# Attention's row maxima: two one-bank buffers and two reductions against one two-bank buffer and one reduction

**Profile.** The page is one execution under the profiler, slowest core; times in us unless marked ns, Lnnn a source line. Parts: engine busy times, 40 slices in busy tenths (PEclk is TensorE's granted clock), DMA queues, the critical chain, the costliest instruction groups (busy, mean ns, idle before and its releaser), DMA issues. The chain is left out here.

```text
span 3412.9 us, 46378 instructions
## 1 busy us (share of the span) xinstructions
PE 3222.1 (94%) x17548; PEld 2763.4 (81%) x17548; DVE 1990.6 (58%) x2792; ACT 1713.4 (50%) x2472; POOL 1407.5 (41%) x916
## 2 busy tenths in 40 slices
PE   7979979999999999999899997997999979999899
PEld 7978857777777777777589996786888859999787
DVE  5638868888888888888553333444333334333432
ACT  4526647777777777777654443003232234544200
POOL 2238858999999999999710000000111000000000
PEclk9989979999999999999899998998999989999899
DMA  8958972323232233331142224886222243222565
GB/s 298 340 197 317 346 263 59 69 65 70 64 59 52 49 66 69 66 69 26 59 186 92 106 90 144 229 228 212 95 95 97 85 148 139 91 93 81 172 191 155
DMA packets 380334, 454.87 MB, mean 133 GB/s; under 512 B 51800, under 2 KB 317400, under 8 KB 367824
## 3 DMA queue, kind: packets, MB, share of 16 engines
q1 hardware_dynamic: 380112, 451.91, 42.8%
HBM read 262.07 MB, written 189.64 MB: 132 GB/s over the span
## 5 line engine op out<-in xcount | busy, mean ns | idle before, releaser
L1331 POOL TENSOR_TENSOR at_acc<-at_acc,at_ph 128x1024 f32<-128x1024 f32 x288 | 691.4, 2401 | 64.4 <-ACT at_ph L1255 48.9
L1376 DVE TENSOR_TENSOR at_pl<-at_sc,at_ph 128x1024 fp32r<-128x1024 f32 x408 | 499.0, 1223 | 127.0 <-ACT at_sc L1256 122.7
L1255 ACT ACTIVATE at_ph<-at_sc 128x1024 fp32r<-128x1024 f32 x408 | 418.5, 1026 | 291.9 <-PE at_sc L1175 283.4
L1364 DVE TENSOR_REDUCE at_mx<-at_mxp 128x1 f32<-128x512 f32 x816 | 521.6, 680 | 36.3 <-PE at_mxp L1186 36.1
L1256 ACT ACTIVATE at_sc<-at_sc 128x1024 f32<-128x1024 f32 x408 | 416.0, 1020 | 0.0
L171 PE MATMUL gm_gate<-gm_h,gm_g_hi 128*128 128x256 f32 x1280 | 367.9, 287 | 6.4 <-DVE gm_g_lo L160 6.4
L172 PE MATMUL gm_gate<-gm_h,gm_g_hi 128*128 128x256 f32 x1280 | 362.2, 283 | 0.0
L173 PE MATMUL gm_gate<-gm_h,gm_g_lo 128*128 128x256 f32 x1280 | 362.1, 283 | 0.0
L1200 PE MATMUL at_o_hi<-at_ph,at_v 128*128 128x512 f32 x816 | 323.4, 396 | 0.1
L1202 PE MATMUL at_o_lo<-at_pl,at_v 128*97 128x512 f32 x816 | 322.4, 395 | 0.0
L1692 POOL TENSOR_TENSOR gm_rstd<-gm_mean,all_mhalf 128x4 f32<-128x4 f32 x40 | 40.3, 1007 | 619.1 <-DVE gm_mean L1832 619.1
(11 more groups left out here) (248 smaller groups left out, 7781.4 us busy)
## 6 DMA issues: line engine op xcount, KB each, us to landing
gm_h<-hT SPq DMA_DIRECT2D x48, 1024.0 KB, 7.2
hT<-lat_n_h SPq DMA_DIRECT2D x28, 1024.0 KB, 7.2
qT<-hd_stq SPq DMA_DIRECT2D x60, 384.0 KB, 6.5
kT<-hd_stk SPq DMA_DIRECT2D x60, 384.0 KB, 5.7
ka_q<-qT SPq DMA_DIRECT2D x120, 192.0 KB, 3.0
sgT<-gm_sg SPq DMA_DIRECT2D x80, 256.0 KB, 2.1
ou_o<-omix SPq DMA_DIRECT2D x40, 512.0 KB, 6.4
ou_sg<-sgT SPq DMA_DIRECT2D x40, 512.0 KB, 7.2
```

Source lines behind the costliest of these rows:

```text
L1255: act.activation(ph[:, g], sc[g % 2][:], ACT.Exp, scale=SCALE).then_inc(p_hi, 1)
L1331: pool.tensor_tensor(acc[:, c.slot, :], f32(ph[:, (g - 1) % 4]).rearrange("p b n -> p (b n)") if t == 1 else acc[:, c.slot, :], now, ALU.a ...
L1364: dve.tensor_reduce(mx[:, c.slot, n:n + 1], mxp[n % 2][:], AX.X, ALU.max).then_inc(mx_in, 1)
L1376: dve.tensor_tensor(pl[:, g], sc[g % 2][:], f32(ph[:, g]), ALU.subtract).then_inc(p_lo, 1)
```

**Old kernel.**

| | us |
|---|---|
| median of 3 runs | 3411.08 |
| lowest and highest | 3408.62, 3411.88 |
| the profiled execution's own time | 3414.65 |
| its span | 3412.9 |
| TensorE busy | 3222.1 (94%) |
| VectorE busy | 1990.6 (58%) |
| ScalarE busy | 1713.4 (50%) |
| GpSimd busy | 1407.5 (41%) |
| reductions of `mxp`, 816 of 680 ns | 521.6 |

**Computes.**

```python
def one_block(qblk):
    s = jnp.einsum('bqhd,bkhd->bhqk', qblk, k, preferred_element_type=jnp.float32) * scale
    p = jax.nn.softmax(s, axis=-1)
    return jnp.einsum('bhqk,bkhd->bqhd', p.astype(v.dtype), v)

o = lax.map(one_block, qb)      # qb: blocks of 128 queries, for all heads
```

**Modification.** The two PSUM buffers `mxp0` and `mxp1`, of one bank each, become one buffer of two banks. TensorE waits for VectorE once for two pieces, ahead of the even one, and signals once, after the odd one. VectorE reduces both banks in one instruction of 128x1024 elements that gives two columns.

```diff
-        mxp = [s.ps(f"mxp{u}", [P, BLK]) for u in range(2)]
+        mxp = s.ps("mxp", [P, 2, BLK])
...
-                        after(pe, mx_in, c.mx0 + (n - 1))
+                        if n % 2 == 0:
+                            after(pe, mx_in, (c.mx0 + n) // 2)
                         qn, kb = (n, c.part) if c.sample else (n // 4, n % 4)
-                        pe.matmul(mxp[n % 2][:], qt[0:QK, c.quad, 0, qn * P:(qn + 1) * P],
-                                  kt[c.kv][0:QK, 0, kb * BLK:(kb + 1) * BLK], start=True,
-                                  stop=True).then_inc(mx_mm, 1)
+                        m = pe.matmul(mxp[:, n % 2, :], qt[0:QK, c.quad, 0, qn * P:(qn + 1) * P],
+                                      kt[c.kv][0:QK, 0, kb * BLK:(kb + 1) * BLK], start=True,
+                                      stop=True)
+                        if n % 2 == 1:
+                            m.then_inc(mx_mm, 1)
...
-                    for n in pieces:
-                        dve.wait_ge(mx_mm, c.mx0 + (n + 1))
+                    for n in pieces[::2]:
+                        dve.wait_ge(mx_mm, (c.mx0 + n) // 2 + 1)
                         if n == 0:
                             after(dve, neg_in, c.n - 1)
-                        dve.tensor_reduce(mx[:, c.slot, n:n + 1], mxp[n % 2][:], AX.X, ALU.max).then_inc(mx_in, 1)
+                        dve.tensor_reduce(mx[:, c.slot, n:n + 2], mxp[:], AX.X, ALU.max).then_inc(mx_in, 1)
                     if len(pieces) and pieces[-1] == c.pieces - 1:
-                        dve.wait_ge(mx_in, c.mx0 + c.pieces)
+                        dve.wait_ge(mx_in, (c.mx0 + c.pieces) // 2)
```

**Predicted.** The prediction took TensorE to bound steady attention, with VectorE having room. Added TensorE waits of 9 us in the prologue and 13 us in the chunks make 22 us on 3411, so 3433 us, between 3421 and 3445.

**Outcome.** New time over old: 1.0052, so slower.

With the change the kernel takes 3428.69 us (median of 5 runs, 3427.15 to 3431.55) against 3410.25 us before (5 runs, 3408.62 to 3411.88): 18.4 us more, a ratio of 1.0052 with a 95% interval of 1.0041 to 1.0064. The profiled execution has a span of 3429.8 us.

What follows compares the result with a forecast made beforehand.

Steps and rivals of the forecast that it cites:

- TensorE sets the pace: Steady attention, 800 to 1000 us: TensorE busy all 200 us with 860 matmuls 0.233 us apart, VectorE busy 177 us.
- time saved on VectorE shortens nothing: Reductions in attention: about 1.2 us merged against 1.27 to 1.29 us for two; VectorE has room, so no time gained.
- The case for the other side: Chunk bubbles vanish and TensorE closes 0.03 us gaps in 408 units, paying back the prologue: 3408 us; faster given chance 0.03.
- The prologue: Before attention's first scores: with one buffer each pair becomes serial, about 2.5 us instead of 1.58 us, 9 us in all.
- The eight pairs ahead of the first negated maxima: In the prologue: each of these eight pairs costs 0.95 us more.
- the account of its last part: Prologue's three pairs after the first negated maxima: most delay hides behind that row's DMA, about 1.5 us remains.
- The chunks: Once in most chunks the copy into half delays the reductions, and TensorE's first load waits too: 13 us in all.
- both factors: Chunks: a bubble of 0.3 us each, at about 42 places over attention, estimated from 37 waits in 1020 us.
- The step that failed in size: Chunks: the first load waits until about 1030.4 instead of 1030.07, taken as a TensorE bubble of 0.3 us.
- the sum: Whole kernel: 9 us of prologue and 13 us of chunks make 22 us on 3411, as TensorE never catches up.

**Why the prediction was right in its direction and its cause, and where its terms were off.**

The main cause of the slowdown is that TensorE, which paces attention, has to wait for a buffer as a whole that it used to get back bank by bank. It acts in two places, and each was run alone: with only the prologue's maxima taken as a whole the kernel took 3420.69 us, with only the chunks' 3421.89 us, against 3411.86 us before in the same sitting. The two losses, 8.8 and 10.0 us, account for the 18.4 us of the whole change, measured in another sitting. Taking the maxima with the same waits but in two reductions took 3433.09 us, so it is the wait and not the merged instruction.

**What bounds.** The prediction said that TensorE sets the pace and that time saved on VectorE shortens nothing. Both held. VectorE's pair of reductions fell from 1.27 to 1.29 us to 1.22 us, as estimated, and with only the chunks' maxima taken as a whole, and those that had to wait put behind four other matmuls, the time came back to 3413.46 us and not below the 3411.86 us of before. The case for the other side was that VectorE's saved time lets TensorE close gaps of 0.03 us in each of 408 units; there are none to close, as the matmuls before follow each other at 0.23 us through scores, maxima and values (1030.06, 1030.29, then the values at 1030.75 us behind two maxima). The Trainium skill, Perfetto Trace Analysis, in "Optimizing Scalar/DVE Operations", says that larger operations can improve throughput if the engine is saturated, and that if VectorE isn't saturated but causes bubbles on other engines, breaking up instructions may let work be completed sooner. This trace agrees on the first count: VectorE, busy 177 of 200 us before, was not what paced TensorE, and the larger operation won nothing. On the second it agrees only where the buffers are handed back one by one too: VectorE's work broken up again into two reductions, with the waits for the whole buffer kept, took no bubble away (3433.09 us).

**The prologue.** In the prologue, where TensorE makes the first 22 maxima in 11 pairs with nothing beside them, 9 us were predicted, from a pair of about 2.5 us instead of 1.58 us. Measured: a pair takes 2.54 us (weight loads at 494.99 and 497.53 us) and the prologue 26.06 us instead of 17.39 us, 8.7 us more. The size held; the account of its last part held only in part. The eight pairs ahead of the first negated maxima cost 7.7 us (from 12.70 to 20.38 us, up to the loads at 504.41 and 512.83 us), where 7.6 were expected. Of the three pairs behind them 1.0 us remained instead of 1.5, and it was not that most of their delay hid behind the DMA that carries the row of negated maxima into the query operand: the first two cost 0.97 and 0.96 us in full, and the last gave 0.94 us back (1.54 us from its first load to the first scores before, 0.60 after), since the scores do not need the buffer that its reduction holds. The DMA has a share of about 0.5 us in that: before, the last of its four issues began near 507.0 us, and they took 2.0 us to land, so the row was there near 509.0 us (an estimate), just ahead of the scores' load at 509.10; after, the scores no longer waited for it.

**The chunks.** In the chunks, where VectorE's addition into `half` pushes a reduction back, 13 us were predicted, from a bubble of 0.3 us at 42 places. The mechanism held, and both factors were off, against each other. The step that failed in size is the one that turned the delay of the weight load into a bubble of the same length. The load normally starts 0.22 us ahead of its matmul (1030.07 and 1030.29 us before), and this lead absorbs half of the delay: the load waits 0.33 us, the matmuls behind it come 0.16 us late. The count was low instead: 42 was an estimate from the 37 waits of before between 620 and 1640 us (over attention that trace shows 41), and the trace after shows 57 from the first scores to the end of attention. The 16 more are the first unit after each of the 11 sample chunks that another chunk follows, and 5 prompt chunks. Before, the second load came late there too, but the wait stayed under what the view shows: at 714.70 us two loads take 0.51 us together instead of 0.42, without a row for a wait, and the shortest waits with a row are of 0.16 us. 57 times 0.16 us are 9.1 us; behind the start of attention, from the tenth `low_of` to the last, the trace lost 8.9 us (1148.5 against 1139.5). From the first scores on it was 7.8 us.

**What the sum left out.** The difference of 1.3 us between 9.1 and 7.8 us is what attention gets back at its start, a term that the prediction did not have. With the prologue alone as a whole, whose chunks had no new bubbles, the stretch from first scores to last `low_of` was 1169.5 us against 1170.8 us. TensorE's granted clock was at its low level of 0.50 until 519.3 us before, so that 23 matmuls behind the first scores at 509.1 us ran slowly; with the whole change it rose 4 us after the first scores, and 9 ran slowly. 14 matmuls at 0.233 instead of 0.43 us are 2.8 us, of which longer waits for `low_of` at the start took about half again. That the slower prologue brought this about is not shown (see the last section).

The sum so becomes 8.7 us for 9 in the prologue and 7.8 us for 13 in the chunks: 16.5 us in the trace instead of 22, and the two profiled executions differ by 16.9 us. The medians differ by 18.4 us; the 2 us between are of the size of the spread between executions, 3 to 4 us. By the medians 18.4 us came of the 22 predicted; the runs of the two halves gave 8.8 us for 9 and 10.0 us for 13, so the excess lies in the chunks' term.

**What to carry to other kernels.**

Before two small instructions of a consumer are merged over two buffers, ask when the producer next wants the first buffer: what the merged instruction saves (0.06 us here) counts only if the consumer sets the pace, while the loss of the overlap counts fully wherever nothing else fills the gap, above all in a prologue where producer and consumer take turns (0.96 us a pair). A short wait may give no row in a view, so the places that a later release will hurt are found by comparing the end of the release with the start of the use, not by counting the waits that are there. And a late release can often be met by moving the work that wants the buffer behind other work of the same engine, which here gave back 8.2 of the 9.7 us that the chunks lost in the trace, and in the medians all but 1.6 us.

**What the runs showed of the hardware that was not expected.**

TensorE's clock rose at different times after the start of dense work, and sooner in the profiled executions with the slower prologue. Through the prologue (493 to 507 us) the granted clock was 0.50, the 1.2 GHz level, in before and after. The timeline of TensorE's matmuls of scores shows where it rose: 0.43 us from one to the next before, 0.23 after. First the kernel before, then the one with the change:

```profile
509.69 0.63 PE L1173 MATMUL at_sc<-ka_q,ka_k 96*128 96x512 f32 x1
510.12 0.63 PE L1175 MATMUL at_sc<-ka_q,ka_k 96*128 96x512 f32 x1
...
518.89 0.62 PE L1171 MATMUL at_sc<-ka_q,ka_k 97*128 97x512 f32 x1
519.32 0.44 PE L1173 MATMUL at_sc<-ka_q,ka_k 96*128 96x512 f32 x1
519.60 0.40 PE L1175 MATMUL at_sc<-ka_q,ka_k 96*128 96x512 f32 x1
519.83 0.39 PE L1171 MATMUL at_sc<-ka_q,ka_k 97*128 97x512 f32 x1
```

```profile
518.93 0.63 PE L1171 MATMUL at_sc<-ka_q,ka_k 97*128 97x512 f32 x1
...
522.35 0.52 PE L1175 MATMUL at_sc<-ka_q,ka_k 96*128 96x512 f32 x1
522.71 0.39 PE L1171 MATMUL at_sc<-ka_q,ka_k 97*128 97x512 f32 x1
522.94 0.40 PE L1173 MATMUL at_sc<-ka_q,ka_k 96*128 96x512 f32 x1
...
524.99 0.50 PE L1171 MATMUL at_sc<-ka_q,ka_k 97*128 97x512 f32 x1 [0.95 <-DVE at_pl L1379]
```

Before, that was 10.2 us after the first scores; after, 3.7 us. The last row is one of the two waits that took part of it back: scores at the full clock come sooner to the buffer that `low_of` has still to free. With the prologue alone as a whole the rise came 4.0 us after the first scores, with the whole change in two reductions 4.4 us. With the prologue of before it came 10.3 us after them where the chunks alone were taken as a whole, but 6.0 us where the chunks' maxima were moved as well:

```profile
513.42 0.63 PE L1175 MATMUL at_sc<-ka_q,ka_k 96*128 96x512 f32 x1
513.85 0.94 PE L1189 MATMUL at_mxp<-ka_k,ka_q 96*128 96x512 f32 x2
514.78 0.50 PE L1171 MATMUL at_sc<-ka_q,ka_k 97*128 97x512 f32 x1
515.12 0.40 PE L1173 MATMUL at_sc<-ka_q,ka_k 96*128 96x512 f32 x1
515.36 0.40 PE L1175 MATMUL at_sc<-ka_q,ka_k 96*128 96x512 f32 x1
```

Up to there that kernel does the same work as the one before, so the moment differs by 4 us for a reason that is not the prologue. Each of the six is one execution: that a slower prologue brings the clock up sooner fits them but is not shown. The 4 us are worth 1.2 us of time: from the first scores to the tenth `low_of` it took 31.3 and 31.5 us in the two executions with the late rise, and 30.1 us in the other four.

At the full clock the matmuls of 512 columns, each with its own weight load, came 0.233 us apart (200 us for 860). The Trainium skill, TensorE: Matmul & The Clock Gate, in "Wait — 56ns, not 53.3ns?", gives 215.7 ns for back-to-back matmuls of this width at 2.4 GHz; here the measurement decides, and the sums go by 0.233 us. At the low level the Trainium skill's 426.7 ns there agrees with the 0.43 us between the scores at 509.69 and 510.12 us.

One thing stayed unexplained and is small: with the prologue alone as a whole, a pair took 2.61 us (loads at 494.03 and 496.64 us), 0.07 us more than with the whole change, some 0.7 us over the prologue, with the same work and a reduction of the same 1.22 us that began later behind its matmuls.
